# A mixer and mixture-of-experts layer: split order in the narrow expert items, and the output projection in three fp32r passes

## The chip, the cores and the metric

The kernel runs on one core of a Trainium2 chip. The metric is the device time of one execution in microseconds (us), lower is better. The engines are TensorE (PE, with its weight loads shown as PEld), VectorE (DVE), ScalarE (ACT), GpSimd (POOL) and SyncE (SP, which here issues DMAs).

## The reference

One residual layer on a sequence of 1024 tokens of width 1024, all float32. Cut to what matters here:

```python
h = rms_norm(x, norm_mix_w); proj = h @ w_in
o_a = gated_deltanet(...)            # 4 heads x 128, normed with gdn_norm_w
o_b = mla(...)                       # 8 heads x 64, normed with mla_out_norm_w
x = x + concatenate([o_a, o_b], -1) @ w_out        # 1024 x 1024
h2 = rms_norm(x, norm_ffn_w)
logits = h2 @ router_w + router_b                  # 32 experts, the top 4 of each token
# per expert e, on the rows routed to it:
hp = xb @ w1[e] + b1[e]                            # 1024 -> 2048
act = clamped_swiglu(hp)                           # -> 1024
y += gate * (act @ w2[e] + b2[e])                  # 1024 -> 1024
return rms_norm(x + y, norm_final_w)
```

## The kernel before

Five stages run one after the other: `project`, `mix`, `route`, `experts`, `finish`. Each stage is one block with a program for each engine; the order of the instructions in each program is written out by hand, and every hand-over is a semaphore. An engine runs its program in order, so an instruction that waits holds up all that stand behind it on that engine. The change touches `route` and `experts`.

`route` works on eight tiles of 128 tokens in eight slots. The first slot is written apart (it also prepares the biases), the last too, and six lie in a loop. In slot i TensorE does the output projection of tile i and the routing of tile i-1. Its order is: eight fp32 products into the first half of the output (`out_products`, L1327, 128x128 weights by 512 columns; the trace has two records for one such product); the eight transposes of h2 of tile i-1 (`turn_h2`, L1335); four products of the second half; the router products (L1342); the eight transposes of the mixture of tile i+1 (`turn_mixed`, L1320 and L1322); the other four products; the transpose of the gates (`turn_gates`, L1347), the count of earlier tokens (`count_earlier`, L1358 and L1359) and the products with the second bias (L1352, fp32r). ScalarE takes the turned mixture out of PSUM as `mixT`, scaled by the norm weights, in one 128x512 and four 128x128 operations (`take_mixed`, L1443 and L1445). VectorE copies `h2T` (L1522), adds the router bias (L1525), then runs a chain of small operations to the top four, the gates, `dense` and `dense_parts` (L1529 to L1552), copies `denseT` (L1555), and then adds the output to x (L1595), which frees the PSUM banks for the next slot. GpSimd takes a root (L1298) and scatters the list entries (L1290). `w_out` is loaded in two halves of 2 MB into SBUF, the second before the router weights and b2.

`experts` works on items. An item is 128 rows of one expert (narrow), or 128 + 64 rows (wide). With the data of this run there are 16 pairs of a wide and a narrow item (`then_wide` is set in the narrow one) and then one narrow item, 33 in all. The weights of an item are 12 units of 128x2048 floats, 1 MB each: units 0 to 7 are w1, units 8 to 11 are w2. SP loads unit u into `raw[u % 6]`; ScalarE copies it to `w_hi` as fp32r (`hi_part`, L2070); VectorE makes `w_lo` = raw - w_hi (`lo_part`, L2194); TensorE multiplies in three fp32r products, x_hi w_hi, x_hi w_lo, x_lo w_hi (L1909 to L1911). SP may load a unit into a slot only once `lo_part` of the unit six before is done, and SP too goes in order of units.

At the end of a narrow item TensorE turns the first half of the gated activations (part A, L1954) inside the last hidden products. After those it waits, in `turn_x(0, 0)` (L1965), until VectorE has read the same PSUM bank (`take_act("A")`, L2255, `act_lo`). It turns the rows of the next item, does `token(8)` (12 products), where a wide item follows turns that one's extra rows (`turn_over_x`, L1970), which wait for `x_lo` (L2199), turns part B, does `token(9)`, waits for `act_lo` of part B (again L2255), and does `token(10)` and `token(11)`. VectorE's order there is `lo_part(10)`, `take_act("A")`, `lo_part(11)`, `take_hidden(3)` (L2216, L2217), `main_gated("B")` (L2221, L2227), `take_x` twice, `lo_part(0)` of the next item, `take_over_x` (L2204), `take_act("B")`, then `lo_part(1)` to `(3)`. ScalarE's is `hi_part(10)`, `take_act("A")`, `hi_part(11)`, `gate("B")` (L2090), `take_x` twice (L2074), `hi_part(0)`, `take_over_x` (L2078), `take_act("B")` (L2098), `hi_part(1)` to `(3)`.

Of the kernel before, what the change touches and what calls it, by code (L numbers as in the profile page):

```python
# [34 lines left out]
P = 128  # L35
# [156 lines left out]
def project(nc, A, m):  # L192

    with ExitStack() as own:
# [45 lines left out]
        pool_turn, zeroed, act_step = sem("pool_turn"), sem("zeroed"), sem("act_step")  # L240
# [376 lines left out]
def mix(nc, A, m):  # L617

    with ExitStack() as own:
# [65 lines left out]
        weights_in, zeroed, pool_turn, gate = sem("weights_in"), sem("mix_zeroed"), sem("mix_pool_turn"), sem("gate")  # L685
# [427 lines left out]
def route(nc, A, m):  # L1113


    with ExitStack() as own:
# [12 lines left out]
        b1_cols, b1_rows = sb("b1_cols", [P, NE, KD, 2]), sb("b1_rows_sb", [NE, 2 * D_FF])  # L1129
        ffn_cols, ffn_diag = sb("ffn_cols", [P, KD]), sb("ffn_diag", [P, KD, P])  # L1130
        b1_hi, b1_lo = sb("b1_hi", [NE, 2 * D_FF], F32R), sb("b1_lo", [NE, 2 * D_FF], F32R)

# [6 lines left out]
        mixT, h2T = pair("mixT", [P, KD, P]), pair("h2T", [P, KD, P])  # L1139
# [28 lines left out]
        route_pe = Stages(sem("route_pe"), ["h2T", "logits", "dense", "place", "bias"])  # L1168
        copy_act, mix_act = Stages(sem("copy_act"), ["copied"]), Stages(sem("mix_act"), ["mixT"])
# [10 lines left out]
        w_loaded = [sem(f"w_out_loaded{b}") for b in range(2)]  # L1180
        r_small, r_zeroed, pool_turn, dve_turn, act_turn = (
            sem(n) for n in ("r_small", "r_zeroed", "r_pool_turn", "r_dve_turn", "r_act_turn"))
# [22 lines left out]
        def _(sp):  # L1205
            store_sp.start(sp)
            def load_w_out(b):
                sp.dma_start(w_out[:, :, 512 * b:512 * b + 512],
                             A["w_out"].rearrange("(k p) f -> p k f", p=P)[:, :, 512 * b:512 * b + 512]).then_inc(w_loaded[b], 16)
# [7 lines left out]
            load_w_out(1)  # L1217
# [4 lines left out]

            sp.wait_ge(pads_made, 1)
# [36 lines left out]
        def _(pool):  # L1260
# [17 lines left out]
            def split_bias():  # L1278
                pool.wait_ge(b1_turned, 4)
                pool.tensor_copy(b1_hi[:], b1_rows[:]).then_inc(b1_split, 1)  # L1280
                pool.wait_ge(b1_split, 1)
                pool.tensor_tensor(b1_lo[:], b1_rows[:], b1_hi[:].bitcast(F32), ALU.subtract).then_inc(b1_split, 1)
                pool.wait_ge(filled, 16)
# [26 lines left out]
        def _(pe):  # L1310
# [14 lines left out]
            def out_products(u, b, tiles):  # L1325
                for k in tiles:
                    done = pe.matmul(pOut[b][:], mixT[u][:, k, :], w_out[:, k, 512 * b:512 * b + 512],  # L1327
                                     start=k == 0, stop=k == KD - 1)
                return done
# [31 lines left out]
            def slot(i, u, p, first=False, last=False):  # L1361
                mix_act.wait(pe, "mixT", i)

                x_dve.wait(pe, "x2", i, back=1)
                pe.wait_ge(w_loaded[0], 16)
# [40 lines left out]
            router(NT - 1, 1)  # L1406
            turn_gates(NT - 1, 1)
            count_earlier(NT - 1, 1)
# [11 lines left out]
        def _(act):  # L1420
# [10 lines left out]

            def copy_mixed(i, u):

                mix_pe.wait(act, "turned", i, back=1)
                act.sem_inc(act_turn, 1)
                act.copy(gdn_s[u][:].unsqueeze(1), m.gdn_o[:, ds(i, 1), :])
                copy_act.mark(act.copy(attn_s[u][:].unsqueeze(1), m.attn_o[:, ds(i, 1), :]), "copied")

            def take_mixed(i, u):
                mix_pe.wait(act, "turned", i)  # L1440
                out_pe.wait(act, "out", i, back=2)
                act.sem_inc(act_turn, 1)
                act.activation(mixT[u][:, 0:4, :], pT[0][:], ACT.Copy, scale=gdn_w[:])  # L1443
                for k in range(4):
                    done = act.activation(mixT[u][:, 4 + k, :], pT[1][:, k, :], ACT.Copy, scale=mla_w[:, k:k + 1])  # L1445
                mix_act.mark(done, "mixT")
# [22 lines left out]
            take_mixed(0, 0)  # L1469
            split_bias()  # L1470
# [7 lines left out]
        def _(dve):  # L1478
            for stages in (x_dve, route_dve):
                stages.start(dve)  # L1480
            dve.wait_ge(r_zeroed, 3)
            dve.tensor_copy(token[:], m.c("row")).then_inc(r_zeroed, 1)

# [12 lines left out]
            mean_attn(1)  # L1496
            dve.wait_ge(r_small, SMALL)
# [21 lines left out]
            def choose(i, u):  # L1519
# [3 lines left out]
                route_dve.mark(done, "h2T")  # L1523
                route_pe.wait(dve, "logits", i)
# [134 lines left out]
            for stages in (x_dve, route_dve):  # L1659
# [9 lines left out]
def experts(nc, A, m):  # L1669
# [5 lines left out]
    with ExitStack() as own:  # L1675
# [53 lines left out]
        pool_turn, sp_turn, pe_turn = sem("e_pool_turn"), sem("e_sp_turn"), sem("e_pe_turn")  # L1729
# [330 lines left out]
        def _(act):  # L2060
# [43 lines left out]
            def item(n, i, wide, then_wide, slot):  # L2104
# [29 lines left out]
                take_x(1, 1, n + 1)  # L2134
                hi_part(0, n + 1, mine)
# [39 lines left out]
        def _(dve):  # L2175
# [88 lines left out]
            def item(n, i, wide, then_wide, slot):  # L2264
# [21 lines left out]
                lo_part(10, n)  # L2286
                take_act("A", 0, n)
                lo_part(11, n)
# [9 lines left out]
                lo_part(0, n + 1)  # L2298
# [4 lines left out]
                take_act("B", 1, n)  # L2303
                lo_part(1, n + 1)
# [79 lines left out]
def build(nc, A, out):  # L2384
    with ExitStack() as ctx:
# [4 lines left out]

        m.gdn_in = nc.dram_tensor("gdn_in", [SEQ, 4 * GW], F32, kind="Internal").ap()
# [72 lines left out]
```

## Time and profile before

| what | value |
|---|---|
| median of 3 runs | 2912.23 us (2909.49 to 2912.55) |
| the profiled execution | 2907.59 us, its span 2905.7 us |
| PE / PEld / DVE / ACT / POOL busy | 2612.6 / 2091.3 / 1873.4 / 1312.7 / 339.5 us |
| `route`, about | 956 to 1153 us of the span |
| `experts`, about | 1156 to 2860 us |
| mean granted TensorE clock | 0.966 |

The busy share of an engine is an average over stages with different limits; the timeline of an engine shows in which order its instructions ran, and in brackets how long it was idle before one and what ended that idle time. The mean granted clock is given against 2.4 GHz; 0.5 is 1.2 GHz.

### The profile page before, as it was taken

The page shows a single profiled execution, that of the slowest core. Times are in us where ns is not written, and L with a number is a line of the kernel's source. Part 1 is how long each engine was busy: PE and PEld are TensorE (multiplying, and loading weights), DVE is VectorE, ACT ScalarE, POOL GpSimd, SP SyncE. Part 2 cuts the span into 40 slices and gives each one's busy share as a digit, 9 for nine tenths or more (in the row PEclk, how much of TensorE's full clock was granted, in tenths as well). Part 3 has the DMA queues.
Part 4 walks back from the last instruction along what each step waited for, and adds up shares of the span by engine and source line. Part 5 has one row for each costly group of instructions (what it writes and reads, how often), then busy time and mean ns, then how long its engine had stood idle before and what let it go on. Part 6 is the DMA issues. An engine that isn't in the chain of part 4 may idle for free. (4 is left out here: it accounts for less than half of the span.)

```text
span 2905.7 us, 41910 instructions
## 1 busy us (share of the span) xinstructions
PE 2612.6 (90%) x13662; PEld 2091.3 (72%) x13662; DVE 1873.4 (64%) x2604; ACT 1312.7 (45%) x1653; POOL 339.5 (12%) x269
## 2 busy tenths in 40 slices
PE   6999958888888796899999999999999999999993
PEld 4877857777777453677877877777787777778772
DVE  2444455555555445777687777778777777776884
ACT  1122223232233220566556556556655655665563
POOL 0000011111111212010101001001100100101010
PEclk9999989999999897899999999999999999999997
DMA  5110020000000321887787688778868877876876
GB/s 198 44 43 25 18 73 15 14 14 14 14 14 4 124 72 63 302 290 260 243 295 273 225 283 280 252 264 287 273 219 292 267 259 267 278 262 228 301 250 247
DMA packets 229510, 519.20 MB, mean 179 GB/s; under 512 B 28912, under 2 KB 29040, under 8 KB 228448
## 3 DMA queue, kind: packets, MB, share of 16 engines
q1 hardware_dynamic: 209808, 465.55, 45.3%
q0 software_dynamic: 14464, 42.00, 5.9%
q10 hardware_dynamic: 5200, 11.17, 1.0%
q8 instruction: 20, 0.33, 0.0%
q14 instruction: 18, 0.15, 0.0%
HBM read 485.56 MB, written 43.32 MB: 182 GB/s over the span
## 5 line engine op out<-in xcount | busy, mean ns | idle before, releaser
L2194 DVE TENSOR_TENSOR w_lo<-raw,w_hi 128x2048 fp32r<-128x2048 f32 x400 | 904.3, 2289 | 231.6 <-ACT w_hi L2070 231.5
L2070 ACT CAST w_hi<-raw 128x2048 fp32r<-128x2048 f32 x400 | 747.6, 1905 | 41.5 <-DMA raw<-in_w 33.4
L1909 PE MATMUL eH<-w_hi,x_hi 128*128 128x512 f32 x1056 | 420.2, 398 | 0.0
L1910 PE MATMUL eH<-w_lo,x_hi 128*128 128x512 f32 x1056 | 419.9, 398 | 0.0
L1911 PE MATMUL eH<-w_hi,x_lo 128*128 128x512 f32 x1056 | 415.3, 393 | 0.0
L1909 PEld LDWEIGHTS eH<-w_hi,x_hi 128*128 128x128 f32 x1056 | 198.7, 188 | 48.0
L1911 PEld LDWEIGHTS eH<-w_hi,x_lo 128*128 128x128 f32 x1056 | 198.5, 188 | 48.0
L1910 PEld LDWEIGHTS eH<-w_lo,x_hi 128*128 128x128 f32 x1056 | 198.8, 188 | 45.2
L1909 PE MATMUL eY<-w_hi,act_hi 128*128 128x512 f32 x528 | 222.2, 421 | 4.4 <-DVE act_lo L2255 4.0
L1873 POOL DMA_INDIRECT y<-act_y,main_places x33 | 52.7, 1596 | 1428.4 <-ACT act_y L2152 790.6
L1911 PE MATMUL eY<-w_hi,act_lo 128*128 128x512 f32 x528 | 211.9, 401 | 0.0
L1910 PE MATMUL eY<-w_lo,act_hi 128*128 128x512 f32 x528 | 211.8, 401 | 0.0
L1915 PE MATMUL eV<-w_hi,x_over 128*128 128x512 f32 x512 | 202.4, 395 | 0.0
L1916 PE MATMUL eV<-w_lo,x_over 128*128 128x512 f32 x512 | 202.1, 395 | 0.0
L466 PE MATMUL pQKV<-hT,w_in_sb 128*128 128x128 f32 x1536 | 174.5, 275 | 1.4 <-issue 1.4
L466 PEld LDWEIGHTS pQKV<-hT,w_in_sb 128*128 128x128 f32 x1536 | 172.8, 192 | 3.4 <-issue 3.4
L2090 ACT ACTIVATE sig<-glu 128x512 f32<-128x512 f32 x66 | 41.7, 631 | 198.6 <-DVE glu L2216 198.6
L1909 PEld LDWEIGHTS eY<-w_hi,act_hi 128*128 128x128 f32 x528 | 102.1, 193 | 32.7 <-issue 11.6
L1327 PE MATMUL pOut<-w_out_sb,mixT 128*128 128x512 f32 x256 | 117.0, 606 | 7.0 <-DVE x L1595 3.2
L2086 ACT COPY low_half<-eV 64x512 f32<-64x512 f32 x64 | 37.4, 585 | 187.1 <-PE eV L1916 187.1
L1911 PEld LDWEIGHTS eY<-w_hi,act_lo 128*128 128x128 f32 x528 | 101.4, 192 | 25.3
L1910 PEld LDWEIGHTS eY<-w_lo,act_hi 128*128 128x128 f32 x528 | 101.8, 193 | 20.2
(388 smaller groups left out, 4128.4 us busy)
## 6 DMA issues: line engine op xcount, KB each, us to landing
raw<-in_w SPq DMA_DIRECT2D x402, 1024.0 KB, 6.8
w_in_sb<-in_w_in ACTq DMA_DIRECT2D x4, 2048.0 KB, 15.0
gdn_in<-gout POOLq DMA_DIRECT2D x8, 1024.0 KB, 4.2
x_in<-in_x SPq DMA_DIRECT2D x8, 512.0 KB, 3.4
w_out_sb<-in_w_out SPq DMA_DIRECT2D x2, 2048.0 KB, 10.5
x<-in_x SPq DMA_DIRECT2D x8, 512.0 KB, 4.0
h_rows<-h SPq DMA_DIRECT2D x8, 512.0 KB, 2.6
y<-x SPq DMA_DIRECT2D x8, 512.0 KB, 3.5
```

Of the source, the lines that this page charges most:

```text
L466: done = pe.matmul(pQKV[g][:, c, :], w_in[:, k, at:at + P], hT[u][:, k, :], start=k == 0, stop=k == KD - 1)
L1327: done = pe.matmul(pOut[b][:], mixT[u][:, k, :], w_out[:, k, 512 * b:512 * b + 512], start=k == 0, stop=k == KD - 1)
L1873: pool.indirect_dma_start(m.y, bass.IndirectOffsetOnAxis(main_places[slot][:, 0:1].bitcast(U32), 0), act_y[:], None, bounds_check=SEQ - 1, ...
L1909: pe.matmul(out, hi, w_hi[s][:, at:at + 512], start=start, stop=False)
L1910: pe.matmul(out, hi, w_lo[s][:, at:at + 512], start=False, stop=False)
L1911: return pe.matmul(out, lo, w_hi[s][:, at:at + 512], start=False, stop=stop)
L1915: pe.matmul(out, both, w_hi[s][:, at:at + 512], start=start, stop=False)
L1916: return pe.matmul(out, both, w_lo[s][:, at:at + 512], start=False, stop=stop)
L2070: hi_act.mark(act.copy(w_hi[u % SPLIT][:], raw[u % RAW][:]), f"u{u}")
L2086: o_act.mark(act.copy(low_half[:], pV[0][OVER:P, :]), f"low{c}")
L2090: e_act.mark(act.activation(sig[:], glu[:], ACT.Sigmoid, scale=ALPHA), f"sig_{part}")
L2194: lo_dve.mark(dve.tensor_tensor(w_lo[u % SPLIT][:], raw[u % RAW][:], w_hi[u % SPLIT][:].bitcast(F32), ALU.subtract), f"u{u}")
```

## The change

In `experts`, for narrow items alone, VectorE does `take_act("A")` ahead of `lo_part(10)` and `lo_part(11)` and `lo_part(0)` after `take_act("B")`; ScalarE does `hi_part(11)` after `gate("B")` and `take_x`. In `route`, `w_out` and the mixture are split into fp32r high and low parts, the output projection is made of three fp32r products for each k, the mixture of tile i+1 is turned right after the first half, the router follows two products of the second half, and the count goes ahead of the gates. `w_out` is loaded in quarters of 512 KB per half into the x2 and h2 buffers. Semaphores that are only counted up, never waited for, become one (`m.turn`), and b1's buffers share memory with others.

```diff
@@ route
-        w_out = sb("w_out_sb", [P, KD, D_MODEL])
+        w_lo, w_hi = sb("w_out_lo", [P, KD, D_MODEL], F32R), sb("w_out_hi", [P, KD, D_MODEL], F32R)
-        mixT, h2T = pair("mixT", [P, KD, P]), pair("h2T", [P, KD, P])
+        mix_hi, mix_lo, h2T = pair("mix_hi", [P, KD, P], F32R), pair("mix_lo", [P, KD, P], F32R), pair("h2T", [P, KD, P])
+        w_raw = [rows[:].rearrange("p (k f) -> p k f", k=2) for rows in (*x2, *h2)]
@@ route, SP
             def load_w_out(b):
+                for q in range(4):
+                    if b:
+                        sp.wait_ge(w_split, q + 1)
+                    sp.dma_start(w_raw[q], A["w_out"].rearrange("(k p) f -> p k f", p=P)[:, 2 * q:2 * q + 2, 512 * b:512 * b + 512])\
+                        .then_inc(w_loaded[q], 16)
...
             sp.dma_start(x[0][:], A["x"][0:P, :]).then_inc(x_loaded[0], 16)
-            load_w_out(1)
             sp.dma_start(router_w[:], A["router_w"].rearrange("(k p) e -> p k e", p=P)).then_inc(r_small, 16)
...
             for n in range(3):
                 sp.dma_start(b2[NE * n:NE * (n + 1), :], A["b2"]).then_inc(r_small, 16)
+            load_w_out(1)
             sp.wait_ge(pads_made, 1)
@@ route, PE
-                mix_act.wait(pe, "mixT", i, back=1)
+                mix_dve.wait(pe, "mix_lo", i, back=1)
...
+            def out_products(u, b, tiles, parts=False):
+                cols = slice(512 * b, 512 * b + 512)
                 for k in tiles:
+                    if parts and k % 2 == 0:
+                        pe.wait_ge(w_split, k // 2 + 1)
+                    pe.matmul(pOut[b][:], mix_hi[u][:, k, :], w_hi[:, k, cols], start=k == 0, stop=False)
+                    pe.matmul(pOut[b][:], mix_hi[u][:, k, :], w_lo[:, k, cols], start=False, stop=False)
+                    done = pe.matmul(pOut[b][:], mix_lo[u][:, k, :], w_hi[:, k, cols], start=False, stop=k == KD - 1)
@@ route, PE slot
-                out_products(u, 0, range(KD))
+                out_products(u, 0, range(KD), parts=first)
+                if not last:
+                    turn_mixed(i + 1, 1 - u)
                  if first:
...
                 else:
                     turn_h2(i - 1, 1 - u)
-                pe.wait_ge(w_loaded[1], 16)
-                out_products(u, 1, range(KD // 2))
+                pe.wait_ge(w_split, 8)
+                out_products(u, 1, range(2))
                 if not first:
                     router(i - 1, 1 - u)
-                if not last:
-                    turn_mixed(i + 1, 1 - u)
-                out_pe.mark(out_products(u, 1, range(KD // 2, KD)), "out")
+                out_pe.mark(out_products(u, 1, range(2, KD)), "out")
...
+                    count_earlier(i - 1, 1 - u)
                     turn_gates(i - 1, 1 - u)
-                    count_earlier(i - 1, 1 - u)
@@ route, ACT
+            def split_weights(b):
+                for q in range(4):
+                    part = (slice(None), slice(2 * q, 2 * q + 2), slice(512 * b, 512 * b + 512))
+                    act.wait_ge(w_loaded[q], 16 * b + 16)
+                    act.copy(w_hi[part], w_raw[q]).then_inc(w_high, 1)
...
                 if not last:
                     copy_mixed(i + 1, 1 - u)
+                if first:
+                    split_weights(1)
+                if not last:
                     take_mixed(i + 1, 1 - u)
...
             take_mixed(0, 0)
+            split_weights(0)
             split_bias()
@@ route, DVE
+            def take_mixed(i, u):
+                mix_act.wait(dve, "mix_hi", i)
+                dve.scalar_tensor_tensor(out=mix_lo[u][:, 0:4, :], in0=pT[0][:], scalar=gdn_w[:], in1=mix_hi[u][:, 0:4, :].bitcast(F32),
+                                         op0=ALU.mult, op1=ALU.subtract)
+                for k in range(4):
+                    done = dve.scalar_tensor_tensor(out=mix_lo[u][:, 4 + k, :], in0=pT[1][:, k, :], scalar=mla_w[:, k:k + 1],
+                                                    in1=mix_hi[u][:, 4 + k, :].bitcast(F32), op0=ALU.mult, op1=ALU.subtract)
+            def split_weights(b):
+                for q in range(4):
+                    part = (slice(None), slice(2 * q, 2 * q + 2), slice(512 * b, 512 * b + 512))
+                    dve.wait_ge(w_high, 4 * b + q + 1)
+                    dve.tensor_tensor(w_lo[part], w_raw[q], w_hi[part].bitcast(F32), ALU.subtract).then_inc(w_split, 1)
...
             mean_attn(1)
+            dve.wait_ge(mix_small, 32)
+            take_mixed(0, 0)
+            split_weights(0)
             dve.wait_ge(r_small, SMALL)
...
                 route_dve.mark(done, "h2T")
+                if then_mixed:
+                    take_mixed(i + 2, u)
                 route_pe.wait(dve, "logits", i)
...
                 if first:
+                    split_weights(1)
                     take_ffn()
                     take_bias(0)
                     take_bias(1)
+                    take_mixed(i + 1, 1 - u)
                 else:
-                    choose(i - 1, 1 - u)
+                    choose(i - 1, 1 - u, then_mixed=not last)
@@ experts, ACT
                 take_act("A", 0, n)
-                hi_part(11, n, mine)
                 if wide:
+                    hi_part(11, n, mine)
...
                 take_x(1, 1, n + 1)
+                if not wide:
+                    hi_part(11, n, mine)
                 hi_part(0, n + 1, mine)
@@ experts, DVE
-                lo_part(10, n)
-                take_act("A", 0, n)
-                lo_part(11, n)
+                if wide:
+                    lo_part(10, n)
+                    take_act("A", 0, n)
+                    lo_part(11, n)
+                else:
+                    take_act("A", 0, n)
+                    lo_part(10, n)
...
                 if wide:
                     take_over(3, i)
-                lo_part(0, n + 1)
+                    lo_part(0, n + 1)
                 if then_wide:
                     take_over_x(0, i + 1)
...
                 take_act("B", 1, n)
+                if not wide:
+                    lo_part(11, n)
+                    lo_part(0, n + 1)
                 lo_part(1, n + 1)
```

## Rows read from the trace of the kernel before

**Rows 1.** Busy time by stretch, routing stage: PE, PEld, DVE, ACT, POOL; then clock, DMA share, GB/s.

```profile
950.00:975.00 25.00, 11.04 (x29) 5.77 (x28) 4.59 (x11) 10.26 (x32) 5.08 (x11) 0.66 0.73 245
...
1020.00:1080.00 60.00, 57.13 (x219) 31.34 (x218) 28.67 (x93) 12.53 (x33) 13.43 (x15) 1.00 0.24 80
```

**Rows 2.** Waits, 1200 to 2820 us: us in total, times, longest.

```profile
PE eT L1965 <- DVE act_lo L2255: 41.6, 16, 2.6
```

**Rows 3.** ACT timeline, end of one narrow item: start, us, idle before.

```profile
1568.46 0.59 ACT L2098 CAST act_hi<-eT 128x512 fp32r<-128x512 f32 x1
...
1576.86 1.91 ACT L2070 CAST w_hi<-raw 128x2048 fp32r<-128x2048 f32 x1
...
1590.86 3.69 ACT L2070 CAST w_hi<-raw 128x2048 fp32r<-128x2048 f32 x2
```

**Rows 4.** DVE timeline of the same item.

```profile
1569.93 2.28 DVE L2194 TENSOR_TENSOR w_lo<-raw,w_hi 128x2048 fp32r<-128x2048 f32 x1
1572.12 0.69 DVE L2255 TENSOR_TENSOR act_lo<-eT,act_hi 128x512 fp32r<-128x512 f32 x1
...
1577.14 1.28 DVE L2199 TENSOR_TENSOR x_lo<-eT,x_hi 128x512 fp32r<-128x512 f32 x2
```

**Rows 5.** PE timeline, one slot of the routing stage.

```profile
1007.77 7.13 PE L1327 MATMUL pOut<-w_out_sb,mixT 128*128 128x512 f32 x16 [0.54 <-DVE x L1595]
1014.74 1.04 PE L1335 MATMUL rH<-const_sb,h 128*128 128x128 f32 x8
...
1019.05 1.87 PE L1342 MATMUL pL<-router_w_sb,h2T 128*128 128x32 f32 x16
1020.75 0.64 PE L1320 MATMUL rT<-const_sb,gdn_s 128*128 128x128 f32 x4
...
1025.67 0.33 PE L1347 MATMUL pG<-const_sb,dense_parts 128*128 128x128 f32 x1 [0.41 <-DVE dense_parts L1552]
...
1027.67 7.13 PE L1327 MATMUL pOut<-w_out_sb,mixT 128*128 128x512 f32 x16 [0.55 <-DVE x L1595]
```

**Rows 6.** PE timeline of the same item.

```profile
1572.87 1.09 PE L1965 MATMUL eT<-ident_e,item_rows 128*128 128x128 f32 x8 [2.60 <-DVE act_lo L2255]
...
1577.97 0.68 PE L1970 MATMUL eT<-ident_e,over_rows 64*128 64x64 f32 x8 [1.21 <-DVE x_lo L2199]
...
1582.42 0.49 PE L1909 MATMUL eY<-w_hi,act_hi 128*128 128x512 f32 x1 [0.39 <-DVE act_lo L2255]
...
1588.12 0.39 PE L1921 MATMUL eH<-b_item,pick 128*128 128x512 f32 x1
```

**Rows 7.** PE waits again, for the extra rows of the wide item.

```profile
PE eT L1970 <- DVE x_lo L2199: 9.6, 8, 1.2
```

**Rows 8.** Groups by form, 915 to 1160 us: count, busy us, mean ns, idle before.

```profile
L1522 DVE COPY h2T<-rH 128x512 f32<-128x512 f32 x16 | 10.3, 686 | 30.9 <-PE rH L1335 30.9
...
L1546 DVE TENSOR_TENSOR gated<-chosen,gates 128x128 f32<-128x128 f32 x8 | 2.3, 292 | 0.3
```

**Rows 9.** DVE timeline, the chain to the gates in a later slot.

```profile
1060.73 0.19 DVE L1525 TENSOR_TENSOR logits<-pL,router_b_sb 128x32 f32<-128x32 f32 x1 [3.85 <-PE pL L1342]
...
1063.78 0.16 DVE L1542 RECIPROCAL gate_sum<-gate_sum 128x1 f32<-128x1 f32 x1 [1.09 <-ACT gates L1450]
...
1065.20 0.19 DVE L1552 TENSOR_TENSOR dense_parts<-dense,dense_parts 128x32 fp32r<-128x32 f32 x1
```

**Rows 10.** PE and DVE timelines, start and first slot of the routing stage.

```profile
966.59 9.46 PE L1327 MATMUL pOut<-w_out_sb,mixT 128*128 128x512 f32 x16 [3.20 <-ACT mixT L1445]
...
975.70 2.46 DVE L1492 TENSOR_SCALAR attn_o<-attn_o,rs_a 128x512 f32<-128x512 f32 x6
...
986.47 1.29 DVE L1595 TENSOR_TENSOR x<-pOut,x 128x512 f32<-128x512 f32 x2 [4.43 <-PE pOut L1327]
```

**Rows 11.** DVE timeline, the end of the routing stage.

```profile
1142.60 0.19 DVE L1559 TENSOR_TENSOR rows<-pL,const_sb 128x32 f32<-128x32 f32 x1 [0.40 <-PE pL L1359]
```

**Rows 12.** The page's DMA issues: KB each, median us from issue to landing.

```profile
raw<-in_w SPq DMA_DIRECT2D x402, 1024.0 KB, 6.8
```

More of the change, by code:

```diff
@@ L1124, in pair @@
             return [sb(f"{name}{u}", shape, dt) for u in range(2)]
[L1126 removed]
+        w_lo, w_hi = sb("w_out_lo", [P, KD, D_MODEL], F32R), sb("w_out_hi", [P, KD, D_MODEL], F32R)
         router_w, router_b = sb("router_w_sb", [P, KD, NE]), sb("router_b_sb", [P, NE])
         gdn_w, mla_w, ffn_w = sb("gdn_w", [P, 1]), sb("mla_w", [P, 4]), sb("ffn_w", [P, D_MODEL])
[L1129 to L1130 removed]
+        ffn_cols = sb("ffn_cols", [P, KD])
         b1_hi, b1_lo = sb("b1_hi", [NE, 2 * D_FF], F32R), sb("b1_lo", [NE, 2 * D_FF], F32R)
+        b1_rows = b1_lo[:].bitcast(F32)
         b2, b2_parts = sb("b2_sb", [P, D_MODEL]), sb("b2_parts", [P, D_MODEL], F32R)
@@ L1138, in route @@
         gdn_s, attn_s = pair("gdn_s", [P, GW]), pair("attn_s", [P, AH * AV])
-        mixT, h2T = pair("mixT", [P, KD, P]), pair("h2T", [P, KD, P])
+        mix_hi, mix_lo, h2T = pair("mix_hi", [P, KD, P], F32R), pair("mix_lo", [P, KD, P], F32R), pair("h2T", [P, KD, P])
+        b1_cols = h2T[0][:, 0:4, :].rearrange("p a w -> p (a w)").rearrange("p (e k two) -> p e k two", e=NE, k=KD)
+        ffn_diag = h2T[1]
         ms_a, rs_a = sb("ms_a", [P, NT]), sb("rs_a", [P, NT])
@@ L1167, in route @@
         mix_pe, out_pe = Stages(sem("mix_pe"), ["turned"]), Stages(sem("out_pe"), ["out"], lead=2)
-        route_pe = Stages(sem("route_pe"), ["h2T", "logits", "dense", "place", "bias"])
-        copy_act, mix_act = Stages(sem("copy_act"), ["copied"]), Stages(sem("mix_act"), ["mixT"])
+        route_pe = Stages(sem("route_pe"), ["h2T", "logits", "place", "dense", "bias"])
+        copy_act, mix_act, mix_dve = Stages(sem("copy_act"), ["copied"]), Stages(sem("mix_act"), ["mix_hi"]), Stages(sem("mix_dve"), ["mix_lo"])
         x_act, gate_act = Stages(sem("x_act"), ["x_sq"]), Stages(sem("gate_act"), ["gates"])
@@ L1179, in route @@
         x2_stored, h2_stored = [sem(f"x2_stored{u}") for u in range(2)], [sem(f"h2_stored{u}") for u in range(2)]
-        w_loaded = [sem(f"w_out_loaded{b}") for b in range(2)]
-        r_small, r_zeroed, pool_turn, dve_turn, act_turn = (
-            sem(n) for n in ("r_small", "r_zeroed", "r_pool_turn", "r_dve_turn", "r_act_turn"))
+        w_raw = [rows[:].rearrange("p (k f) -> p k f", k=2) for rows in (*x2, *h2)]
+        w_loaded = [sem(f"w_out_loaded{q}") for q in range(4)]
+        w_high, w_split = sem("w_high"), sem("w_split")
+        r_small, r_zeroed = sem("r_small"), sem("r_zeroed")
+        pool_turn = dve_turn = act_turn = m.turn
         filled, scattered, pads_made = sem("filled"), sem("scattered"), sem("pads_made")
@@ L1323, in turn_mixed @@
                 mix_pe.mark(done, "turned")
-            def out_products(u, b, tiles):
+            def out_products(u, b, tiles, parts=False):
+                cols = slice(512 * b, 512 * b + 512)
                 for k in tiles:
-                    done = pe.matmul(pOut[b][:], mixT[u][:, k, :], w_out[:, k, 512 * b:512 * b + 512],
-                                     start=k == 0, stop=k == KD - 1)
+                    if parts and k % 2 == 0:
[3 more added lines that the diff above has]
+                    done = pe.matmul(pOut[b][:], mix_lo[u][:, k, :], w_hi[:, k, cols], start=False, stop=k == KD - 1)
                 return done
@@ L1361, in slot @@
             def slot(i, u, p, first=False, last=False):
-                mix_act.wait(pe, "mixT", i)
+                mix_dve.wait(pe, "mix_lo", i)
                 x_dve.wait(pe, "x2", i, back=1)
-                pe.wait_ge(w_loaded[0], 16)
-                out_products(u, 0, range(KD))
+                out_products(u, 0, range(KD), parts=first)
+                if not last:
+                    turn_mixed(i + 1, 1 - u)
                 if first:
@@ L1442, in take_mixed @@
                 act.sem_inc(act_turn, 1)
-                act.activation(mixT[u][:, 0:4, :], pT[0][:], ACT.Copy, scale=gdn_w[:])
+                act.activation(mix_hi[u][:, 0:4, :], pT[0][:], ACT.Copy, scale=gdn_w[:])
                 for k in range(4):
-                    done = act.activation(mixT[u][:, 4 + k, :], pT[1][:, k, :], ACT.Copy, scale=mla_w[:, k:k + 1])
-                mix_act.mark(done, "mixT")
+                    done = act.activation(mix_hi[u][:, 4 + k, :], pT[1][:, k, :], ACT.Copy, scale=mla_w[:, k:k + 1])
+                mix_act.mark(done, "mix_hi")
             def take_gates(i, u):
@@ L1478, in _ @@
         def _(dve):
-            for stages in (x_dve, route_dve):
+            for stages in (x_dve, route_dve, mix_dve):
                 stages.start(dve)
@@ L1482, in _ @@
             dve.tensor_copy(token[:], m.c("row")).then_inc(r_zeroed, 1)
+            def take_mixed(i, u):
[5 more added lines that the diff above has]
+                                                    in1=mix_hi[u][:, 4 + k, :].bitcast(F32), op0=ALU.mult, op1=ALU.subtract)
+                mix_dve.mark(done, "mix_lo")
+            def split_weights(b):
[3 more added lines that the diff above has]
+                    dve.tensor_tensor(w_lo[part], w_raw[q], w_hi[part].bitcast(F32), ALU.subtract).then_inc(w_split, 1)
             def mean_attn(n):
@@ L1658, in _ @@
             add_biases(NT - 1, 1)
-            for stages in (x_dve, route_dve):
+            for stages in (x_dve, route_dve, mix_dve):
                 stages.end()
@@ L2389, in sb_in @@
             return stack.enter_context(nc.sbuf_tensor(name, shape, dt))
+        m.turn = ctx.enter_context(nc.semaphore("turn"))
         m.gdn_in = nc.dram_tensor("gdn_in", [SEQ, 4 * GW], F32, kind="Internal").ap()
```

16 lines of the change are left out of this document (7 added, 9 removed).

## The prediction, made before the changed kernel was run

> **What bounds the kernel now.** I read the page first, then the busy time by stretch, then the waits of TensorE in the expert stage, then the timelines of three engines around its longest wait, and last the same for one slot and for the start of the routing stage. TensorE is busy 90% of the span, and in the routing slots 57.13 of 60 us [rows 1], so time comes from two places only: stretches where it stands still, and products that it need not do. In the expert stage the one large wait is that of `turn_x` for `act_lo` of part A: 2.6 us in each of the 16 narrow items of the window [rows 2]. VectorE is the cause. ScalarE had the high part ready at 1568.46 + 0.59 = 1569.05 [rows 3], but VectorE did a unit copy of 2.28 us first and came to `act_lo` at 1572.12 [rows 4]. In a routing slot the period is 1027.67 - 1007.77 = 19.90 us, of which the eight fp32 products of half the output take 1014.74 - 1007.77 = 6.97 [rows 5].
>
> **Narrow items.** VectorE now starts `act_lo` where the copy of unit 10 started, at 1569.93, or 2.19 us sooner; `turn_x` starts at 1570.68 and its wait shrinks from 2.60 to 0.41 us [rows 4, 6]. Everything that VectorE does afterwards up to `x_lo` has one unit copy less ahead of it (unit 11 goes away, unit 10 stays), so `x_lo` moves by the same 2.2 us, and TensorE's wait for it stays: before, TensorE worked 1577.97 - 1.21 - 1572.87 = 3.89 us after the start of `turn_x`; now it is there at 1574.57 and the extra rows can go at 1577.97 - 2.20 = 1575.77, a wait of 1.20 [rows 6]. (The trace shows this wait in only 8 of the 16 items [rows 7]. I take it that in the others slower products filled the same time, and that they end alike.) From there TensorE works 1582.42 - 0.39 - 1577.97 = 4.06 us to the end of `token(9)`, at 1579.83, and waits for `act_lo` of part B. That is now the long way round: ScalarE is free of `x_hi` at 1576.86 - 2.20 = 1574.66, does the high parts of units 11 and 0 (3.69 for two [rows 3]), takes the extra rows and part B (0.59 each as in [rows 3]) and is done at about 1579.5; VectorE, which has stood still since `x_lo` because the two low parts were put behind part B, follows with 0.6 for the extra rows (already under way) and 0.69 for part B and TensorE goes on at 1580.4. A wait of 0.57 where it was 0.39. `token(10)` and `token(11)` then take 1588.12 - 1582.42 = 5.70 [rows 6]; the low part of unit 11 is ready at 1580.3 + 2.2 = 1582.5, before `token(11)` at 1583.3. The item ends at 1586.1 in place of 1588.12: 2.0 us, and for 16 items 32 us. The last narrow item is followed by none, and its part A was late by ScalarE as well; I give it 1 us. Bounds: 2.2 us for an item if only the first wait moves, 1.0 if part B comes 1 us later than I have it. Units 0 to 3 of the next item end on VectorE some 2.5 us later against TensorE; the wide item first needs unit 2 after 42 products, 42 x 5.70/24 = 10 us in, so nothing is late.
>
> **Output projection.** Three fp32r products a k-tile: half an output is 24 of them. Exactly 24 fp32r products are the 5.70 us above, so a half costs 5.70 for 6.97, a tile 2.54 us less. From below: the two records of an fp32 product are two passes each, and 6.97/32 = 0.218 us a pass would give 5.23; from above I have no row slower than 5.70/24 = 0.238. I take 5.70, as it is the same instruction with its weight loads. What this trace shows is that 32 passes cost 6.97 us. The Trainium skill (FP8 and Floating Point Precision, TensorE Precision Notes) says that true FP32 is four passes through the array; three of four would make it 5.23, the lower bound, and the tile 3.48 less. The expert rows say that an fp32r product is dearer than a quarter of an fp32 one, and I go by them.
>
> **A routing slot, step by step**, with time 0 at the first product: first half 5.70; turned mixture 0.88 (twice the 0.44 of four transposes, as 0.60 less its overlap), 6.58; turned h2 0.87, 7.45; two k-tiles 1.43, 8.88. VectorE has copied h2T by 7.6 + 1.3 (two of 0.686 [rows 8]) = 8.95, so the router starts at 9.0 and takes 1020.75 - 1019.05 = 1.70 [rows 5], 10.7; six k-tiles 4.28, 15.0; the count 0.32 is now ahead of the gates, 15.3. On VectorE `mix_lo` costs one 128x512 and four 128x128 operations, by the nearest rows 0.69 + 4 x 0.29 = 1.86 at most and 1.5 with their overlap [rows 8]. It lies from 8.9 to 10.6, beside the router, and logits cannot start before 10.85 anyway: free. If that cover went it would cost up to 0.3 us a slot. From logits to `dense_parts` were 1065.39 - 1060.73 = 4.66 us, 1.09 of them a wait for ScalarE, which then had the mixture to take [rows 9]; that work is now done earlier, and some 0.6 of this wait goes. So `dense_parts` is ready at 10.85 + 4.05 = 14.9, ahead of TensorE: the slot stays bound by TensorE. From the transpose of the gates to the next slot 1027.67 - 1025.67 = 2.00 (gates, `denseT`, the additions to x that free the banks) [rows 5]. Sum 17.3 against 19.90, 2.6 less; for the six slots of the loop and the last one 7 x 2.6 = 18.2. A GpSimd that scatters four times 1.3 us a slot has room.
>
> **The start of the stage gets longer.** Before, the first product waited only for `mixT`, at 966.59 [rows 10]. Now behind ScalarE come VectorE's `mix_lo` (1.6), to 968.3, and the first quarter of `w_lo` (half of 2.28), to 969.5; one quarter every 1.15 us after that. The first 24 products then take 5.70 and, like the 16 records of before that took 9.46 for 6.97 [rows 10], 2.5 more at the low clock: 977.6. The mean granted clock from 950 to 975 is 0.66, with 1.2 GHz as its low level, and TensorE was busy for 11.04 of those 25 us [rows 1]. The Trainium skill (TensorE: Matmul & The Clock Gate, What's actually happening) has throttled as the default and activity as what releases it. By that rule the longer wait cannot keep the old slow stretch but moves it along, which is what I priced; the sum is the same without it. VectorE goes on from the last quarter at 972.9 with ffn_diag (1.2, as a quarter's low part) and six scalings (2.46 [rows 10]), so ScalarE can copy tile 1 at 976.6 to 977.7, and only then splits the second half: four high parts (half of 1.91 each [rows 3]) to 981.6, and VectorE behind it four low parts to 983.5. TensorE has turned the mixture (0.9), spread the norm weight (1.8) and turned two biases (0.9) by 981.4 and waits for them until 983.6; 24 products, 989.2; the additions to x 1.3, 990.6. Before, they ended at 986.47 + 1.29 = 987.76 [rows 10]. 2.9 us lost, once. At the other end, the count ahead of the gates takes the 0.40 wait of [rows 11] off the chain to the item table: 0.4. Route as a whole: 18.2 - 2.9 + 0.4 = 15.7, with 0 to 26 as bounds.
>
> **Hidden.** The moves of loads: half 2 of w_out goes behind the small loads, and behind `w_split`; issued from 969.6 it is there by 977.7, when ScalarE can first use it. SP's new waits for `w_split` hold the list of pads and x of tile 1 behind them until about 973; that x is first added in the second slot, past 1000. TensorE's wait for eight splits holds only the second half of tile 0 and is priced above. The one semaphore for counts and the shared memory order nothing new on the critical way.
>
> **The sum** is made against the profiled execution, 2907.6 us (its span 2905.7): 32 + 1 + 15.7 = 49 us less, 2859. The median of the runs shown is 4.6 us above it, and I take the difference over: 2912.2 - 49 = 2863 us.
>
> **Rivals.** *Part B takes the place of part A* (12%). For: units 11 and 0 now stand ahead of part B on ScalarE and VectorE idles meanwhile. Against: the timeline leaves only 0.57 us. Were it 1.6, an item would save 1.0, and the time be 2863 + 16 = 2879. *The routing stage gives nothing* (12%): the two splits of w_out at the start are worse than 2.9 us (a longer slow clock, loads in quarters that come late), and VectorE's chain with `mix_lo` in it sets the slot. For: VectorE gets 1.5 us more per slot, in the middle of its chain. Against: it lies beside the router. Time 2863 + 16 = 2879. *Late unit 5* (4%), the one that ends above before: SP may load unit 5 of the wide item only when the low part of unit 11 is done, and that moves from 1575.0 to 1582.5. All later loads stand behind it. ScalarE wants it at 1590.86 + 1.85 - 2.0 = 1590.7 [rows 3], 8.2 us later; the median landing is 6.8 us [rows 12]. VectorE's next deadline leaves 4 us more, so from a landing of 12.2 us TensorE waits, and beyond 15.2 us the item loses more than it and the routing stage save. At 17 us an item loses 4.8 - 2.0 = 2.8, 16 x 2.8 - 16 = 29 us slower: 2941. Against it: a landing of 6.8 already has queueing in it. *The change does not do what it says* (4%): TensorE's wait is refilled by the next hand-over in both places; 2912.
>
> **How the numbers follow.** The forecast has 68%, the rivals the 32% above. Range: the low end takes 5.23 for a half (7.5 us less over 16 halves) and a first slot at half its price and a little of the part B wait, 2850; the high end takes in either of the two rivals at 2879 with some room, 2883. About 0.2% (6 us) is what can be told from no change. Faster: 68 + 24 = 92%, same 4%, slower 4%.
>
> **What would show it.** Right: TensorE's wait at `turn_x` about 0.4 us, that before the extra rows 1.2 in all 16, that for `act_lo` of part B 0.5 to 0.7; pairs 2.0 us shorter; routing slots of 17.3; x of the first tile done near 990.6. Wrong: a wait of TensorE for `w_lo` at the start of a wide item, slots of 18.5 or more with a wait for `dense_parts`, or ScalarE waiting for raw data of unit 5.

## The result, and the profile after

The changed kernel takes 2863.09 us, the median of 4 runs (2861.69 to 2867.42), against 2910.86 for the kernel before measured beside it (4 runs, 2908.68 to 2912.55): a ratio of 0.9839 with a 95% interval of 0.9822 to 0.9856, or 1.6% faster. The forecast was 2863 (2850 to 2883). The profiled execution took 2861.69 us with a span of 2859.8, which is 45.9 us less than the span of before.

First the busy line of its page and the raw loads (KB each, median us to landing); the second answers to [rows 12]:

```profile
PE 2583.0 (90%) x13790; PEld 2108.1 (74%) x13790; DVE 1893.8 (66%) x2652; ACT 1315.3 (46%) x1661; POOL 350.4 (12%) x269
...
raw<-in_w SPq DMA_DIRECT2D x402, 1024.0 KB, 6.6
```

TensorE does 29.6 us less, VectorE 20.4 more, and the busy shares hardly move: they don't tell where 46 us went. The first product of the expert stage does. It starts at 1176.34 us before and at 1162.78 after, so the routing stage gave 13.6 us, and the other 32.3 came behind it. A pair of items (from the first product of one wide item to that of the next) takes 1566.16 - 1465.73 = 100.43 us where it took 1588.12 - 1485.56 = 102.56, so the 16 narrow items gave 34; the last item and the stage behind it lost 1.6.

**The narrow items.** TensorE's waits from 1180 to 2770 us (total, times, longest), for [rows 2] and [rows 7]:

```profile
PE eT L2015 <- DVE x_lo L2246: 19.2, 16, 1.2
PE eY L1954 <- DVE act_lo L2302: 7.6, 16, 0.5
PE eT L2010 <- DVE act_lo L2302: 6.3, 16, 0.4
```

The wait of 2.6 us at `turn_x` is 0.4. That before the extra rows is 1.2 as before, now in all 16 items, and that for part B has grown to 0.5. The timeline of one item (start, us, idle before), for [rows 6]:

```profile
1550.82 1.09 PE L2010 MATMUL eT<-ident_e,item_rows 128*128 128x128 f32 x8 [0.40 <-DVE act_lo L2302]
...
1555.92 0.68 PE L2015 MATMUL eT<-ident_e,over_rows 64*128 64x64 f32 x8 [1.19 <-DVE x_lo L2246]
...
1560.46 0.49 PE L1954 MATMUL eY<-w_hi,act_hi 128*128 128x512 f32 x1 [0.48 <-DVE act_lo L2302]
...
1566.16 0.40 PE L1966 MATMUL eH<-b_item,pick 128*128 128x512 f32 x1
```

From the end of the last hidden product (1550.42) to the next item are 15.74 us; before they were 1588.12 - 1570.27 = 17.85. The difference is 2.1 us an item. VectorE's side of it, for [rows 4]:

```profile
1550.08 0.68 DVE L2302 TENSOR_TENSOR act_lo<-eT,act_hi 128x512 fp32r<-128x512 f32 x1
1550.68 2.28 DVE L2241 TENSOR_TENSOR w_lo<-raw,w_hi 128x2048 fp32r<-128x2048 f32 x1
...
1555.09 1.28 DVE L2246 TENSOR_TENSOR x_lo<-eT,x_hi 128x512 fp32r<-128x512 f32 x2
1559.04 0.69 DVE L2251 TENSOR_TENSOR x_over<-eT,x_over 128x512 fp32r<-128x512 f32 x1 [2.68 <-ACT x_over L2123]
1559.65 0.68 DVE L2302 TENSOR_TENSOR act_lo<-eT,act_hi 128x512 fp32r<-128x512 f32 x1
1560.25 11.09 DVE L2241 TENSOR_TENSOR w_lo<-raw,w_hi 128x2048 fp32r<-128x2048 f32 x5
```

`act_lo` of part A now stands ahead of the copy of unit 10, and VectorE is idle for 2.68 us ahead of the extra rows, behind ScalarE, which does two unit copies first.

The last narrow item is followed by none, and it got longer. ScalarE and TensorE there:

```profile
2790.18 1.91 ACT L2115 CAST w_hi<-raw 128x2048 fp32r<-128x2048 f32 x1 [1.33 <-DMA raw<-in_w]
...
2796.67 1.09 PE L2010 MATMUL eT<-ident_e,item_rows 128*128 128x128 f32 x8 [1.36 <-DVE act_lo L2302]
```

ScalarE waits for raw weights twice (1.33 and 1.40 us; before once, 2.04), and TensorE's wait at `turn_x` is 1.36 us where it was 0.43.

**The routing stage.** One slot on TensorE, for [rows 5]:

```profile
1010.24 0.50 PE L1340 MATMUL pOut<-w_out_hi,mix_hi 128*128 128x512 f32 x1 [0.46 <-DVE x L1640]
...
1015.93 0.60 PE L1330 MATMUL rT<-const_sb,gdn_s 128*128 128x128 f32 x4
...
1027.55 0.50 PE L1340 MATMUL pOut<-w_out_hi,mix_hi 128*128 128x512 f32 x1 [0.46 <-DVE x L1640]
```

And `mix_lo` and the logits on VectorE in the same slot:

```profile
1019.08 0.74 DVE L1509 SCALAR_TENSOR_TENSOR mix_lo<-rT,gdn_w,mix_hi 128x512 fp32r<-128x512 f32 x1
1019.74 1.12 DVE L1512 SCALAR_TENSOR_TENSOR mix_lo<-rT,mla_w,mix_hi 128x128 fp32r<-128x128 f32 x4
1021.23 0.19 DVE L1568 TENSOR_TENSOR logits<-pL,router_b_sb 128x32 f32<-128x32 f32 x1 [0.37 <-PE pL L1356]
```

A half is 1015.93 - 1010.24 = 5.69 us for 6.97, a slot 17.31 for 19.90, and after `mix_lo` VectorE still waits 0.37 us for the router: the new work is covered. The wait for the gates (0.41) is gone; with the count ahead of the gates there is one for `denseT` in its place (990 to 1135 us):

```profile
PE rH L1366 <- DVE denseT L1598: 2.7, 7, 0.4
```

The start of the stage went worse than forecast. Its lines on TensorE, for [rows 10]:

```profile
970.31 0.77 PE L1340 MATMUL pOut<-w_out_hi,mix_hi 128*128 128x512 f32 x1 [6.85 <-DVE w_out_lo L1520]
...
984.12 0.51 PE L1340 MATMUL pOut<-w_out_hi,mix_hi 128*128 128x512 f32 x1 [2.02 <-DVE w_out_lo L1520]
...
985.86 0.63 PE L1340 MATMUL pOut<-w_out_hi,mix_hi 128*128 128x512 f32 x1
```

On VectorE:

```profile
988.65 1.12 DVE L1512 SCALAR_TENSOR_TENSOR mix_lo<-rT,mla_w,mix_hi 128x128 fp32r<-128x128 f32 x4
991.57 1.29 DVE L1640 TENSOR_TENSOR x<-pOut,x 128x512 f32<-128x512 f32 x2 [1.80 <-PE pOut L1342]
```

And the busy time of two stretches (PE, PEld, DVE, ACT, POOL, then the granted clock), for [rows 1]:

```profile
950.00:975.00 25.00, 7.38 (x26) 5.88 (x26) 11.96 (x21) 14.53 (x36) 5.08 (x11) 0.59 0.58 176
975.00:1000.00 25.00, 22.38 (x103) 17.04 (x103) 16.36 (x30) 8.93 (x16) 2.81 (x3) 0.93 0.28 101
```

The additions to x of tile 0 end at 992.86 where they ended at 987.76. Behind the wait of 2.02 us the products are slow a second time, 0.63 us of one where 0.39 is the rule. From 984.12 to the transposes at 991.37 the half takes 7.25 us for 5.70.

### The profile page after: what moved, and what is told of

It is laid out like the page before. It is cut to its first block and busy times, and to the rows that moved or that the text cites. A ratio compares the mean times of both kernels' runs of the same rounds, so it can differ in the third digit from the quotient of the medians.

```text
span 2859.8 us, 42224 instructions
## 1 busy us (share of the span) xinstructions
PE 2583.0 (90%) x13790; PEld 2108.1 (74%) x13790; DVE 1893.8 (66%) x2652; ACT 1315.3 (46%) x1661; POOL 350.4 (12%) x269
## 5 line engine op out<-in xcount | busy, mean ns | idle before, releaser
L1954 PEld LDWEIGHTS eH<-w_hi,x_hi 128*128 128x128 f32 x1056 | 198.8, 188 | 47.8
L1918 POOL DMA_INDIRECT y<-act_y,main_places x33 | 59.8, 1811 | 1385.3 <-ACT act_y L2199 782.1
L1961 PEld LDWEIGHTS eV<-w_lo,x_over 128*128 128x128 f32 x512 | 96.2, 188 | 23.1
```

The source lines that it names most:

```text
L1918: pool.indirect_dma_start(m.y, bass.IndirectOffsetOnAxis(main_places[slot][:, 0:1].bitcast(U32), 0), act_y[:], None, bounds_check=SEQ - 1, ...
L1954: pe.matmul(out, hi, w_hi[s][:, at:at + 512], start=start, stop=False)
L1961: return pe.matmul(out, both, w_lo[s][:, at:at + 512], start=False, stop=stop)
```

## The experiments

**1 and 2. Each part alone.** One kernel has the changed orders of the narrow items with the routing stage of before; the other has the changed routing stage with

```diff
-                else:
-                    take_act("A", 0, n)
-                    lo_part(10, n)
+                lo_part(10, n)
+                take_act("A", 0, n)
+                lo_part(11, n)
```

and the rest of the item's order of before.

> Only the order in narrow items is changed, the routing stage is that of before. Theory: 2.0 us for each of 16 narrow items and about 1 for the last, so 33 us below before, 2878, with waits of TensorE of 0.4 (turn_x), 1.2 (extra rows) and 0.5 (act_lo of part B) in each. Rival (part B or a late unit 5 takes the place of part A): 16 us or less below before, 2895 or more.

> Only the routing stage is changed, the items are those of before. Theory: seven slots 2.6 us shorter, the first one 5.1 longer by the trace of the changed kernel (2.9 was forecast), so 13 to 14 us below before, 2897. Rival (the narrow items gain from the routing change, or the two parts meet in each other's way): a sum of the two parts that differs from 48 us by more than 5.

The items alone: 2878.81 us, a ratio of 0.9891 (0.9874 to 0.9907) to the 2911.06 of before in the same series, 32.3 less. The routing stage alone: 2895.48, 0.9951 (0.9934 to 0.9968), 15.6 less. The sum is 47.9, and the whole change gave 47.8: the parts add up. The items gave the 33 that were forecast, the routing stage a little more than the 13 to 14 expected of this run. In the second kernel TensorE's waits in the items are those of before, and slow products show in 8 of the 16 again:

```profile
PE eT L2010 <- DVE act_lo L2300: 39.0, 15, 2.6
PE eT L2015 <- DVE x_lo L2244: 9.6, 8, 1.2
```

**3. Is it part A's early hand-over that pays?** The changed routing stage, and in narrow items only this on VectorE, nothing on ScalarE:

```diff
-                    lo_part(10, n)
                     take_act("A", 0, n)
+                    lo_part(10, n)
                 lo_part(11, n)
```

> The changed routing stage; in narrow items only act_lo of part A goes ahead of unit 10, units 11 and 0 stay where they were on both engines. Theory: x_lo still has two units ahead of it, so the wait of 2.6 at turn_x falls to 0.4 and that before the extra rows grows from 1.2 to 3.4; no gain over the routing change alone, 2895. Rival: the early part A is worth 2 us an item by itself, 2864.

2920.5 us in a single run: 25 us slower than the routing stage alone, where no difference was expected. The trace accounts for it. The waits came as forecast (total, times, longest):

```profile
PE eT L2015 <- DVE x_lo L2244: 50.9, 15, 3.4
...
PE eT L2010 <- DVE act_lo L2300: 6.1, 15, 0.4
```

They are 3.8 us an item against 4.2 before, so the waits alone would leave it a little faster. What was not expected is what follows the longer one. The same kernel's TensorE in one item:

```profile
1674.03 1.08 PE L2015 MATMUL eT<-ident_e,over_rows 64*128 64x64 f32 x8 [3.39 <-DVE x_lo L2244]
1675.04 1.11 PE L1999 MATMUL eT<-ident_e,act_y 128*128 128x128 f32 x4
...
1686.30 0.40 PE L1966 MATMUL eH<-b_item,pick 128*128 128x512 f32 x1
```

The four transposes of part B take 1.11 us for 0.66, and from the extra rows to the next item are 12.27 us, where before 1690.68 - 1680.53 = 10.15. That is one of the seven worse items; in the other nine it is 11.05 (1997.91 - 1986.86 in one). The extra rows themselves start 7.7 us behind the last hidden product in both kernels, so the difference is the slow products, less the wait of 0.39 for part B, which is gone: 0.9 or 2.1 to 2.2 us an item, 23 us in 16. So the rival (2 us an item from part A alone) fell. With part A early and both units ahead of `x_lo`, the wait only moves, into a place where it costs more. The changed kernel differs from this one in units 11 and 0 on VectorE and in unit 11 on ScalarE at once; that a single unit copy sets the wait for `x_lo` is shown by run 5 against run 4, which moves one alone.

Why it cost less before is seen in two narrow items of the kernel before, the first with slow products after its wait, the second without:

```profile
1265.20 1.97 PE L1965 MATMUL eT<-ident_e,item_rows 128*128 128x128 f32 x8 [2.60 <-DVE act_lo L2255]
1270.47 0.71 PE L1970 MATMUL eT<-ident_e,over_rows 64*128 64x64 f32 x8
1280.45 0.39 PE L1921 MATMUL eH<-b_item,pick 128*128 128x512 f32 x1
...
1675.43 1.09 PE L1965 MATMUL eT<-ident_e,item_rows 128*128 128x128 f32 x8 [2.61 <-DVE act_lo L2255]
...
1680.53 0.68 PE L1970 MATMUL eT<-ident_e,over_rows 64*128 64x64 f32 x8 [1.19 <-DVE x_lo L2199]
```

1.97 us for the transposes or 1.09, and 15.25 us to the next item in both (1280.45 - 1265.20 and 1690.68 - 1675.43). All 16 narrow items of before take 15.25 to 15.27 us. The slow stretch lay ahead of a wait of 1.2 us for VectorE, which took it up.

**4. The wait for part B.** The changed kernel with this on ScalarE in narrow items:

```diff
                 if not wide:
                     hi_part(11, n, mine)
-                hi_part(0, n + 1, mine)
+                if wide:
+                    hi_part(0, n + 1, mine)
...
                 take_act("B", 1, n)
+                if not wide:
+                    hi_part(0, n + 1, mine)
```

> The changed kernel, with ScalarE's high part of unit 0 put behind the extra rows and part B in narrow items. Theory: the wait of 0.5 us for act_lo of part B goes, as ScalarE has one unit less ahead of it, 16 x 0.5 = 8 us below the changed kernel, 2855. Rival: unit 0 now comes late to the next item and TensorE waits there as long, 2863 or more.

2852.87 us, 0.9801 (0.9785 to 0.9818) of before: 10 below the changed kernel (8 expected). From the turned rows to the next item are 14.60 us for 15.34, so the wait of 0.48 was worth 0.74: it is counted from the end of a product of 0.39 us, and without it the next would have begun 0.23 us after that one's start. The wait for part B is gone from the list, the other two stand:

```profile
PE eT L2015 <- DVE x_lo L2249: 17.9, 15, 1.2
PE eT L2010 <- DVE act_lo L2305: 6.3, 16, 0.4
```

**5. Unit 10 late too.** As 4, and on VectorE:

```diff
                 else:
                     take_act("A", 0, n)
-                    lo_part(10, n)
...
                 take_x(1, 1, n + 1)
+                if not wide:
+                    lo_part(10, n)
```

> As the run before, and VectorE's low part of unit 10 put behind x_lo in narrow items. Theory: the wait of 1.2 us before the extra rows stood only because unit 10 was still ahead of the gating and x_lo; with 2.2 us less ahead it goes, and that for part B too, so an item saves 1.7 us more than in the changed kernel, 16 x 1.7 + 1 = 28 us, 2835; left is the 0.4 at turn_x. Rival: units 10, 11 and 0 are done so late in a row that token(10) or the next item waits for w_lo, or loads of units 4 and 5 come late: no gain over the run before, 2855 or more.

2832.30 us, 0.9733 (0.9717 to 0.9749): 31 below the changed kernel, 28 expected. Of TensorE's waits up to 2750 us one is left, the 0.4 at `turn_x`, and the extra rows follow without a pause:

```profile
1447.21 1.09 PE L2010 MATMUL eT<-ident_e,item_rows 128*128 128x128 f32 x8 [0.41 <-DVE act_lo L2305]
...
1451.03 0.71 PE L2015 MATMUL eT<-ident_e,over_rows 64*128 64x64 f32 x8
...
1460.57 0.39 PE L1966 MATMUL eH<-b_item,pick 128*128 128x512 f32 x1
```

13.36 us from the turned rows to the next item, for 15.25 before and 15.34 in the changed kernel. Five low parts stand in a row behind part B, as in the changed kernel. Counted from the turned rows, the low part of unit 10 begins 3.4 us later than there (1450.47 - 1447.21 against 1550.68 - 1550.82), and that of unit 11 some 2.8 us sooner (1453.87 - 1447.21 = 6.66 for 9.43). So this run delays the load of unit 4, not that of unit 5. No wait shows for it in 16 items, but in the last narrow one the loads are late:

```profile
2761.51 1.91 ACT L2115 CAST w_hi<-raw 128x2048 fp32r<-128x2048 f32 x1 [4.42 <-DMA raw<-in_w]
...
2767.98 1.97 PE L2010 MATMUL eT<-ident_e,item_rows 128*128 128x128 f32 x8 [3.64 <-DVE act_lo L2305]
```

TensorE waits 3.64 us there, for 1.36 in the changed kernel, and its products are slow behind it. The price of late loads is small here, and not nothing.

**6. The first slot.** The changed kernel with quarter waits in the second half of the first slot:

```diff
-                        pe.wait_ge(w_split, k // 2 + 1)
+                        pe.wait_ge(w_split, 4 * b + k // 2 + 1)
...
-                pe.wait_ge(w_split, 8)
-                out_products(u, 1, range(2))
+                out_products(u, 1, range(2), parts=first)
...
-                out_pe.mark(out_products(u, 1, range(2, KD)), "out")
+                out_pe.mark(out_products(u, 1, range(2, KD), parts=first), "out")
```

> The changed kernel, where in the first slot the second half of the output projection waits for the four w_out quarters one by one in place of all eight splits at once. Theory: TensorE's 2.0 us of standing still before that half goes, and with it the second stretch of the low clock (1.7 us); but VectorE has mix_lo of tile 1 until 989.8, so the additions to x start there and not at 991.6, and the first slot gets 1.8 us shorter, not 3.7. Rival: the low clock comes anyway, or the order of VectorE does not matter: 0 or 3.7 us.

2864.22 us in a single run, no gain. Here the stage itself began 2.1 us later than in the changed kernel (963.64 for 961.52), so it is read from its own start. The additions to x came 1.9 us sooner, as forecast from VectorE's order: 28.16 us into the stage for 30.05. The next slot gave 1.5 back, 18.85 us for 17.33. Its start on TensorE:

```profile
993.13 0.50 PE L1340 MATMUL pOut<-w_out_hi,mix_hi 128*128 128x512 f32 x1 [2.32 <-DVE x L1639]
...
1000.36 0.60 PE L1330 MATMUL rT<-const_sb,gdn_s 128*128 128x128 f32 x4
```

A half of 7.23 us for 5.69. TensorE waited 2.32 us for VectorE in place of 2.02 for the splits, and the slow products came behind that wait. Theory and rival were each half right: the order of VectorE sets the additions, and the low clock comes anyway.

**7. The router behind four k-tiles**, `range(4)` and `range(4, KD)` in place of `range(2)` and `range(2, KD)` in the changed kernel.

> The changed kernel with the router behind four products' k-tiles of the second half, as before, in place of two. Theory: logits come 1.35 us later and dense_parts with them, which TensorE then waits for about 1.1 us in each slot: slots of 18.4 in place of 17.3, 2871. Rival (the slot is bound by TensorE's own work with room to spare): slots of 17.3 or less, 2863.

2876.4 us in a single run; 3.3 of that stand ahead of the stage (964.79 for 961.52). The wait is there, smaller than expected:

```profile
PE pG L1361 <- DVE dense_parts L1595: 6.2, 7, 0.9
PE pOut L1340 <- DVE x L1640: 3.4, 7, 0.6
```

By VectorE's additions to x, three of the six intervals are 18.15 us, 0.8 more than 17.32, and three are 19.7. In those the first half takes 1039.73 - 1032.47 = 7.26 us. So the place of the router is worth 0.8 us a slot, and as much again through the clock: behind three short waits (0.88, 0.38, 0.46) near one another it fell in three of six, and behind the last two alone, in the changed kernel, in none.

**8. All together.** As 5, with 6, with the gates ahead of the count again, and in narrow items

```diff
+                    e_dve.wait(pe, "lo_B", n, back=1)
+                    turn_x(0, 1)
+                    e_dve.wait(pe, "lo_A", n)
+                    turn_x(1, 0)
```

where `take_x` and the wait before the extra rows follow the swapped banks.

> The kernel with unit 10 late, and with three more: the two halves of the next rows swap PSUM banks in narrow items so that the one that needs no act_lo is turned first (theory: the last 0.4 us at turn_x goes, 16 x 0.4 = 6), the quarters of the run above (1.8), and the gates ahead of the count in each slot, as before the change, since TensorE arrives later than dense_parts (0.3 x 7 = 2). Theory: 2832 - 10 = 2822. Rival: the extra rows now wait for the second half of x_lo, and the gates are not ready when TensorE is: 2830 or more.

2825.29 us, 0.9707 (0.969 to 0.9723) of the 2911.48 of before in its series: 7 below run 5, where 10 were expected, and the fastest of all, 2.9% below before. A pair of items is 98.10 us for the 98.46 of run 5, and in the item stage TensorE's waits came down to one, in the last item:

```profile
PE eT L2009 <- DVE act_lo L2307: 0.7, 1, 0.7
```

The slots are 17.0 us (1045.11 - 1028.11 between additions to x) for 17.3: with the gates ahead of the count each is 0.3 shorter, and the wait of 0.38 for `denseT` is gone from the list, so the count ahead of the gates costs that much in a slot. The quarters gave what 6 shows, next to nothing.

## Why the prediction was right

*`turn_x` and `x_lo`.* Forecast 0.41, 1.20 and 0.57 for the three waits; 0.40, 1.19 and 0.48 in the item shown. The step that `x_lo` moves with the number of unit copies ahead of it is what run 3 and run 5 turn round: no unit fewer and the wait moves to the extra rows (3.4), one fewer and it stays at 1.2, two fewer and it is gone. Forecast 33 us for the items, measured 32.3; two errors cancel in that. An item saves 2.1 us and not 2.0, 34 us for 16. The last item was to give 1 us and lost 1.0, as ScalarE waited for its weights and TensorE 1.36 us at `turn_x` for 0.43; the sum had a term there for the order of the engines and none for the loads. What delayed them is not shown. What follows the last item took another 0.6.

*The assumption about the eight items without the second wait* held: both kinds end alike (15.25 us). The prediction had no row for its slower products; the rows in run 3 show them.

*Half an output at 5.70*, from 24 fp32r products of the expert stage: 5.69. The lower bound of 5.23, from a quarter of an fp32 product, did not come true. The Trainium skill's four passes for true FP32 (FP8 and Floating Point Precision, TensorE Precision Notes) give that bound; no run here shows how many passes an fp32 product makes, and three fp32r products cost 0.82 of one and not 0.75.

*The slot*, 17.3 forecast, 17.31 measured, `mix_lo` covered, `dense_parts` ahead of TensorE. The part of it that chose the cover (the router two k-tiles in) is confirmed by run 7, whose cost I put at 1.1 us and which is 0.8 without the clock.

*The start of the stage* is the step that missed: 2.9 us forecast, 992.86 - 987.76 = 5.1 measured. About 0.6 of it came at the beginning: the small norm weights landed later, `mix_hi` began at 965.40. The larger term is 1.55 us of slow products in the second half: the sum had TensorE wait 2.2 us for the last splits (981.4 to 983.6; it was 2.02) and left the clock where it was. I priced the low clock behind the first, long wait and not behind the second, short one. (At the first wait the sum also set 9.46 us, which runs to the end of the last product, against 6.97 from start to start; from start to start it was 975.88 - 966.59 = 9.29, so the low clock cost 2.3 there and not 2.5.) The Trainium skill (TensorE: Matmul & The Clock Gate, What's actually happening) has the low clock as the default that activity releases. The trace agrees, with 0.59 as the mean granted clock from 950 to 975 us and 0.93 from 975 to 1000. Behind the wait of 2.02 us the products are slow from 985.43 to 988.42, and from 985 to 990 the mean is 0.66.

*The count ahead of the gates* was taken as free in the slot and worth 0.4 at the end. At the end it gave about that: from the last additions to x to the first expert product are 50.76 us for 51.28. In the slot it costs 0.3 each (run 8), which was inside the 17.3 of the forecast without being named a loss. The forecast of 15.7 for the routing stage against the 13.6 of the trace is the 2.2 of the first slot. The terms add up to 48.7 us and the spans differ by 45.9: 2.1 less from the routing stage, 1.9 more from the 16 items, 2.0 less from the last item and 0.6 behind it. That the medians differ by 47.8, and the time came out within 0.1 us of the forecast, is so far luck: a median stands 4.6 us over the profiled execution in the runs first shown and 1.4 in those of after.

*Late unit 5*: no wait of ScalarE for raw data shows from 1180 to 2770 us, and the median landing is 6.6 us. ScalarE waiting for raw data was named as a sign of being wrong; it shows in the last narrow item alone.

## What to carry to other kernels

When a hand-over is moved ahead of one long instruction on a busy engine, count how many long instructions still stand ahead of the *next* hand-over on that engine. Here the first move alone made the kernel 25 us slower, and the copies that went behind the next hand-over as well paid. A wait has the price of what follows it too: the slow products behind a wait of 2.60 us cost nothing where another wait came next, and those behind one of 2.02 us cost 1.55 us where dense products came. A sum over an existing trace that keeps each engine's order and each release sized the waits of an item and a slot here to 0.1 us; it missed where the clock changed and where loads came late. And two terms that miss in opposite directions hide in a good total, so each is to be checked by itself, the last pass of a loop too.

## What the runs showed of the hardware

An fp32r product of 128 by 512 with its weight load costs 5.69/24 = 0.237 us here, while one fp32 product costs 6.97/8 = 0.871: three for one save 18%.

The granted clock fell behind waits much shorter than the one that I had priced (6.85 us, at the start of the routing stage): behind 2.02 us, 2.32 us, 2.60 us (in 8 of 16 like items) and 3.4 us (in all 16), and, in three of six slots, behind three waits of 0.4 to 0.9 us close to each other. It reads 0.50, which is 1.2 GHz, from 1266 to 1268 us of the kernel before, behind a wait of 2.60, and from 1674 to 1679 us of run 3, behind one of 3.39. With waits of 0.4, 1.2 and 0.5 us in an item, slow products showed in none of 16. A fall cost 1.5 us where dense products follow (halves of 7.25 for 5.70), and 0.9 to 2.2 us an item in run 3.

The stages ahead of the change begin and end up to 3.3 us apart between executions of the same code (the first transposes of the routing stage start from 961.45 to 964.79 us). A gain of 2 us in a later stage is to be read from that stage's own start.
